# Column sums of the modulation, decay rates and an operand split in a two-block kernel

**Profiler page.** How to read it: one execution, slowest core, us unless ns; L and a number is a source line. 1 busy time by engine, 2 the same in 40 slices (tenths; PEclk the granted TensorE clock), 3 DMA queues, 4 the chain that set the end, 5 groups by cost and what they waited for, 6 DMA issues and landing times.

```text
span 3494.1 us, 38094 instructions
## 1 busy us (share of the span) xinstructions
PE 2382.4 (68%) x14750; PEld 2035.6 (58%) x14750; DVE 2875.2 (82%) x3467; ACT 1009.5 (29%) x1529; POOL 1259.2 (36%) x975
## 2 busy tenths in 40 slices
PE   8869999989899999999989899300044430003444
PEld 7859999988788888888989779200011110001111
DVE  7698867867886886887777857899999999998777
ACT  1404433434644544453565545100000000000000
POOL 6351101101110110110000000468866788887663
PEclk7779999989999999999999999655567665556777
DMA  9517968868796996896454245899999999999998
GB/s 362 211 25 284 343 241 297 328 242 286 263 324 242 325 326 240 316 324 210 157 170 133 83 159 188 326 383 427 427 427 427 407 427 425 427 427 427 427 427 346
DMA packets 223692, 1069.00 MB, mean 306 GB/s; under 512 B 24344, under 2 KB 30488, under 8 KB 157592
## 3 DMA queue, kind: packets, MB, share of 16 engines
q0 software_dynamic: 119808, 704.70, 50.6%
q1 hardware_dynamic: 103704, 361.87, 29.0%
HBM read 1062.80 MB, written 3.67 MB: 305 GB/s over the span
## 4 chain that ended last, share of the span: by engine, by line
PE 52%; DVE 18%; POOL 15%; DMA 9%; issue 4%; ACT 2%; DVEq 0%; SPq 0%; ACTq 0%
PE ps L593 52%; POOL wide L1734 6%; DMA wide<-in_up,idx_t 5%; DVE acts L2611 5%; POOL wide_b L1734 4%; POOL raws L1734 3%; DMA wide_b<-in_up,idx_t 2%; DVE wide L2539 1%; POOL a_acc L1734 1%; DMA a_raws<-in_ada 1%; DVE a_raws L2468 1%; DVE a_acc L1774 1%; DMA raws<-in_up,idx_t 1%; DVE a_raws L2465 1%; ACT acts L1274 1%
## 5 line engine op out<-in xcount | busy, mean ns | idle before, releaser
L593 PE MATMUL ps<-opa_both,w_hi 128*128 128x256 f32 (+1 forms) x5024 | 1153.8, 318 | 44.1 <-DVE opa_both L1833 23.9
L1750 DVE TENSOR_TENSOR raws_r<-raws,w_hi 128x1024 fp32r<-128x1024 f32 x607 | 729.2, 1224 | 286.0 <-ACT w_hi L1213 281.8
L593 PEld LDWEIGHTS ps<-opa_both,w_hi 128*128 128x128 f32 x5024 | 832.4, 194 | 107.2 <-issue 41.3
L593 PE MATMUL ps<-opa_both,raws_r 128*128 128x256 f32 x3152 | 883.4, 284 | 0.0
L1213 ACT ACTIVATE w_hi<-raws 128x1024 fp32r<-128x1024 f32 x607 | 637.8, 1057 | 710.8 <-PE ps L593 440.8
L593 PEld LDWEIGHTS ps<-opa_both,raws_r 128*128 128x128 f32 x3152 | 609.5, 193 | 7.4
L1649 POOL DMA_DIRECT2D a_raws<-in_ada x320 | 169.2, 529 | 1183.3 <-DVE a_acc L1774 925.8
L593 PE MATMUL ps<-opb_both,w_hi 128*128 128x512 f32 (+1 forms) x1952 | 578.3, 361 | 4.8 <-DVE opb_both L2434 4.8
L593 PE MATMUL ps<-opb_both,raws_r 128*128 128x256 f32 x1616 | 442.3, 282 | 0.0
L1774 DVE SCALAR_TENSOR_TENSOR a_acc<-a_raws,csil,a_acc 128x1024 f32<-128x1024 f32 x317 | 400.9, 1297 | 15.1 <-DMA a_raws<-in_ada 15.0
L593 PEld LDWEIGHTS ps<-opb_both,w_hi 128*128 128x128 f32 x1952 | 343.4, 190 | 57.2 <-DVE opb_both L2434 5.7
(11 more groups left out here) (438 smaller groups left out, 3411.1 us busy)
## 6 DMA issues: line engine op xcount, KB each, us to landing
raws<-in_w SPq DMA_DIRECT2D x607, 512.0 KB, 4.6
a_raws<-in_ada POOLq DMA_DIRECT2D x320, 512.0 KB, 5.8
a_raws<-in_ada SPq DMA_DIRECT2D x28, 512.0 KB, 8.5
raws<-in_ada SPq DMA_DIRECT2D x24, 512.0 KB, 9.5
acts<-in_ada SPq DMA_DIRECT2D x12, 512.0 KB, 7.8
x_res<-in_xT SPq DMA_DIRECT2D x1, 2048.0 KB, 12.6
out<-x_res SPq DMA_DIRECT2D x2, 1024.0 KB, 24.2
wide<-in_up,idx_t POOLq DMA_INDIRECT x109, 25.9
```

The source lines that it names most:

```text
L593: return nc.tensor.matmul(out, lhs, rhs, start=start, stop=stop)
L1750: TT(w_lo[p % RAW].rearrange("p b n -> p (b n)"), raw[p % RAW], w_hi[p % HI][:, :, :].rearrange("p b n -> p (b n)").bitcast(F32), ALU.subt ...
```

**Timings so far.**

| what | us |
|---|---|
| median of 3 runs (3488.05 to 3501.41) | 3496.19 |
| the profiled execution: its span | 3494.1 |
| TensorE busy, whole span | 2382.4 |
| VectorE busy, whole span | 2875.2 |
| TensorE busy from 868 to 1680 us (feed-forward; granted clock 0.97) | 795.57 of 812 |
| VectorE busy in the same stretch | 655.18 |
| the group of modulation sums in the merge, from 514.84 us | 11.31 |
| granted clock from 520 to 530 us | 0.50 |
| TensorE's wait for the low half of the merged operand, at 752.8 us | 9.3 |
| granted clock from 762.5 us to 768, 774, 780 and 786 us | 0.63, 0.67, 0.50, 0.70 |
| last group of modulation sums, from 1647.38 us | 10.68 |

**Reference program.**

```python
# both blocks: six vectors of 2048 from the condition, used as shift, scale and gate
mod = silu(c) @ w_ada + b_ada                      # [2048] @ [2048, 12288], once for each block
sh1, sc1, gt1, sh2, sc2, gt2 = split(mod, 6)
# block one
h = rms_norm(x, g) * (1 + sc1) + sh1
z = h @ w_in                                       # SSM input, q, k, v and two gates
merged = sigmoid(ga) * (y_ssm @ w_proj_ssm) + sigmoid(gb) * (y_attn @ w_proj_attn)
x = x + gt1 * (merged @ w_out)
x = x + gt2 * ffn(rms_norm(x) * (1 + sc2) + sh2)   # 2048 -> 8192 -> 2048
# block two (its recurrent branch uses softplus(-lam)), then a lookup of 128 rows a token
log_a = -8 * r * softplus(-lam)
out = x + gt2 * peer_ffn(...)
```

**Patch.** VectorE sums each accumulator along its rows in blocks of 32 columns with a reduction that turns blocks of 32x32 (`ada_fold`), so that 32 columns an accumulator are left, in four groups of partitions. TensorE adds those by matmuls with a constant `fold` of four stacked 32x32 identities (`fold_quarters`): four a group, of up to 32 moving columns, eight in the first group. The sums of groups 2 to 5 stand at other rounds: after round 5 of the output projection, and at the end of rounds 47, 95 and 143 instead of 48, 96 and behind the last; the reductions stand three rounds ahead of the end of a group. The decay rates are computed in rounds 7 and 10 of the merge, and the split of the merged operand is done in part in the merge's last round: three of four steps ahead of the last row.

```diff
--- before.py
+++ after.py
@@ -283,7 +283,7 @@
 
 CON = {}
 CON_N = (("ident", P), ("swap", P), ("rope_cos", T), ("rope_sin", T), ("causal", 3 * P), ("cmp_add", 2 * 16),
-         ("cmp_mul", 2 * 16), ("bucket", 384), ("iota16", 16))
+         ("cmp_mul", 2 * 16), ("bucket", 384), ("iota16", 16), ("fold", 32))
 
 
 def _consts():
@@ -353,6 +353,7 @@
     hot[32] = rel < 0
     put("bucket", hot)
     put("iota16", np.broadcast_to(np.arange(16, dtype=np.float32), (P, 16)))
+    put("fold", np.tile(np.eye(32, dtype=np.float32), (4, 1)))
     return out
 
 
@@ -383,6 +384,7 @@
         kcr = sb("kcr", [P, 2, 32])
         vcx = sb("vcx", [P, 32])
         cs = sb("cs", [P, 3, 16])
+        fold_t = sb("fold_t", [P, P])
         with ExitStack() as over:
             raws_r = over.enter_context(nc.sbuf_tensor("raws_r", [P, RAW, 8, P], F32R))
         w_lo = [raws_r[:, i, :, :] for i in range(RAW)]
@@ -645,8 +647,10 @@
                             half(i, 1)
                     if between:
                         between(j)
-                    if beat is not None and (beat + j) % BEATS == 0:
-                        ada_sums(2 + (beat + j) // BEATS)
+                    if beat == 0 and j == 5:
+                        ada_sums(2)
+                    if beat is not None and (beat + j) % BEATS == BEATS - 1:
+                        ada_sums(3 + (beat + j) // BEATS)
                     if sums and (j >= 5 if swapped else j >= 2):
                         for k in range(4) if swapped and j == 5 else (j - 2,):
                             sums(k)
@@ -671,15 +675,18 @@
 
                 return add
 
+            def fold_quarters(h0, n, first, last):
+
+                rows = fold_t[:, 32 * h0:32 * (h0 + n)].rearrange("p (j r) -> p r j", r=4)
+                for r in range(4):
+                    m = mm(ps[32 * r:32 * r + 32, 7, 8 * h0:8 * (h0 + n)], cst("fold"), rows[:, r, :], first, last)
+                return m
+
             def ada_sums(g):
 
-                pe.wait_ge(S["ada"], 64 * (g + 1) - len(ON_PE))
+                pe.wait_ge(S["adaf"], g + 2)
                 pe.wait_ge(S["adacol"], g)
-                for h in range(HALVES):
-                    for b in range(8):
-                        m = mm(ps[:, 7, 8 * h + b:8 * h + b + 1], a_acc[:, h, b * P:(b + 1) * P], ones[:, 0:1],
-                               True, True)
-                m.then_inc(S["adaps"], 1)
+                fold_quarters(0, HALVES, True, True).then_inc(S["adaps"], 1)
 
             def norm(n):
 
@@ -722,23 +729,16 @@
                                    csil[:, 0, k:k + 1], False, False)
                         m.then_inc(S["adan"], 1)
 
-            def pair_sums(h0, steps):
-
-                pe.wait_ge(S["ada"], steps)
-                for h in range(h0, h0 + 2):
-                    for b in range(8):
-                        m = mm(ps[:, 7, 8 * h + b:8 * h + b + 1], a_acc[:, h, b * P:(b + 1) * P], ones[:, 0:1],
-                               False, h == HALVES - 1 and b == 7)
-                return m
-
             mm(ps[:, 7, 0:32], ident, stat[:, 0, :], True, False)
             pe.wait_ge(S["csl"], 2)
             direct_steps(0, 8)
             norm(0)
             direct_steps(8, 44)
-            pair_sums(0, STEPS[31][1] if 31 not in ON_PE else STEPS[30][1])
+            pe.wait_ge(S["adaf"], 1)
+            fold_quarters(0, 2, False, False)
             direct_steps(44, 64)
-            pair_sums(2, BY_DVE).then_inc(S["adaps"], 1)
+            pe.wait_ge(S["adaf"], 2)
+            fold_quarters(2, 2, False, True).then_inc(S["adaps"], 1)
 
             def turn_b(j):
 
@@ -928,7 +928,6 @@
                 for g in range(2):
                     merge_term(n, g)
             wait_freed(pe, GRP["out"] - 2)
-            wait_freed(pe, GRP["out"] - 1)
             linear(PAN["out"], GRP["out"], opa, ready=("op", 16, 4), beat=0, swapped=True, sums=plain_sums(4),
                    both=opa_both)
             for q in range(4):
@@ -936,7 +935,6 @@
                        both=opa_both)
                 linear(PAN["ff"] + 64 * q + 32, GRP[f"ff2_{q}"], opb, ready=("hid", 16 * q, 1),
                        beat=32 + 32 * q, sums=double_sums(20) if q == 3 else None, both=opb_both)
-            ada_sums(5)
 
             linear(PAN["xr"], GRP["in2"], opa, 8, ready=("op", 28, 2), swapped=True)
 
@@ -1390,6 +1388,12 @@
             head_exp(7)
             split_to(PAN["merge"] + 5)
             take_probs(7)
+            def merged_high(j):
+
+                wait_freed(act, GRP["merge"] + 4 * j + 3)
+                s = slice(4 * j, 4 * j + 4)
+                nc.scalar.activation(opa_hi[:, s, :], tmp[:, s, :], ACT.Copy).then_inc(S["nh"], 1)
+
             for n in range(16):
                 base = PAN["merge"] + 6 * n
                 for g in range(2):
@@ -1399,11 +1403,11 @@
                         wait_freed(act, GRP["merge"] + n - 2)
                     nc.scalar.activation(sg[:, 2 * (n % 2) + g, :], ps[:, 4 * (n % 2) + g, 0:T],
                                          ACT.Sigmoid).then_inc(S["msig"], 1)
+                if n == 15:
+                    for j in range(3):
+                        merged_high(j)
                 split_to(base + 6 + AHEAD)
-            wait_freed(act, GRP["out"] - 1)
-            for j in range(4):
-                s = slice(4 * j, 4 * j + 4)
-                nc.scalar.activation(opa_hi[:, s, :], tmp[:, s, :], ACT.Copy).then_inc(S["nh"], 1)
+            merged_high(3)
             keep_up(PAN["out"], 16, True, square_row(GRP["out"]))
             root(2, rstd[:, 1, :], rstd[:, 0, :])
             operand(1, modcol(3))
@@ -1774,13 +1778,25 @@
                         ins = STT(a_acc[:, h, :], source, c, a_acc[:, h, :], ALU.mult, ALU.add)
                     ins.then_inc(S["ada"], 1)
 
+            def ada_fold(h0, n, steps):
+
+                dve.wait_ge(S["ada"], steps)
+                for h in range(h0, h0 + n):
+                    m = V.tensor_reduce(fold_t[:, 32 * h:32 * h + 32], a_acc[:, h, :].rearrange("p (b x) -> p b x", x=32),
+                                        AX.X, ALU.add, apply_transpose=True)
+                m.then_inc(S["adaf"], 1)
+
             def on_beat(b):
 
                 g, at = 3 + b // BEATS, b % BEATS
-                if at == 1:
+                if b == 0:
+                    ada_fold(0, HALVES, 64 * g - len(ON_PE))
+                if b == 6 or b and at == 0:
                     ada_cols(g - 1)
                 first, last = beat_ada(at)
                 ada_steps(64 * g + first, 64 * g + last)
+                if at == BEATS - 3:
+                    ada_fold(0, HALVES, 64 * (g + 1) - len(ON_PE))
 
             def ada_cols(g):
                 dve.wait_ge(S["adaps"], g + 1)
@@ -1839,16 +1855,12 @@
                 link(TS(mean, mean, -0.5, 1.5, ALU.mult, ALU.add))
                 link(TT(r, r, mean, ALU.mult))
 
-            ops = [8]
-
-            def operand_lo(src):
-
-                for j in range(4):
+            def operand_lo(j0, j1):
+
+                for j in range(j0, j1):
                     s = slice(4 * j, 4 * j + 4)
-                    dve.wait_ge(S["nh"], ops[0] + 1)
-                    TT(opa_lo[:, s, :], src[:, s, :], opa_hi[:, s, :].bitcast(F32), ALU.subtract).then_inc(S["op"], 1)
-                    ops[0] += 1
-
+                    dve.wait_ge(S["nh"], 8 + j + 1)
+                    TT(opa_lo[:, s, :], tmp[:, s, :], opa_hi[:, s, :].bitcast(F32), ALU.subtract).then_inc(S["op"], 1)
 
             V.memset(mix[32:33, 1, 0:8], NEG).then_inc(S["init"], 1)
             V.memset(stat[:, :, :], 0.0).then_inc(S["init"], 1)
@@ -1916,8 +1928,15 @@
             TT(par(FI), u, den, ALU.mult).then_inc(S["par"], 1)
 
             ada_steps(0, 16)
-            norm_rows(lambda j: ada_steps(16 + 4 * j, 20 + 4 * j))
+            def beside_norm(j):
+
+                ada_steps(16 + 4 * j, 20 + 4 * j)
+                if j == 3:
+                    ada_fold(0, 2, max(STEPS[q][1] for q in range(32) if q not in ON_PE))
+
+            norm_rows(beside_norm)
             ada_steps(48, 64)
+            ada_fold(2, 2, BY_DVE)
             rest_to(2)
             ada_cols(0)
             dve.wait_ge(S["adacol"], 1)
@@ -2090,6 +2109,28 @@
                 dve.wait_ge(S["pv"], UNITS + 2 * u + 2)
                 TS(acts[:, h, qs], ps[:, 2 + u % 2, 0:P], 1.0, None, ALU.mult).then_inc(S["ov"], 1)
 
+            room = kcr[:, :, :].rearrange("p a n -> p (a n)")
+            nl, e8, z8, s8, q8 = (room[:, 8 * i:8 * i + 8] for i in range(5))
+
+            def decay_rates(part):
+
+                if part == 0:
+                    link(TS(nl, col("lru_lam_2", 0, 8), -1.0, None, ALU.mult))
+                    link(TT(nl, nl, col("lru_lam_2", 0, 8), ALU.min))
+                    exp(e8, nl, [vcx[:, 8 * i:8 * i + 8] for i in range(4)])
+                else:
+                    link(TS(z8, e8, 2.0, None, ALU.add))
```

(38 more changed lines are left out.)

**Forecast.** TensorE was taken to set the time up to about 2205 us. Gains of 6 (start), 14 (merge group), 22 (transition) and two feed-forward 10s, less 6 (new matmuls) and 6 (late VectorE), gave 50 us: 3446 us, between 3428 and 3464.

**Effect.** New time over old: 0.9883, so faster.

The changed kernel takes 3457.76 us (median of 4 runs, 3452.93 to 3459.78) beside 3498.80 us before (4 runs): ratio 0.9883, 95% interval 0.9864 to 0.9901. It is 41 us faster; the two profiled executions span 3451.1 and 3494.1 us, 43.0 us apart.

What follows compares the result with a forecast made beforehand.

Steps and rivals of the forecast that it cites:

- its 50 us up to the gathers: Total gain forecast while TensorE sets the time, up to about 2205 us: 50 us.
- a group of sums costs more than its own time: Modulation sums on TensorE: 64 one-column records took 8.77 us and lowered the clock, so a group costs about 10 us.
- VectorE hides the reductions, and the new matmuls are short: Four VectorE reductions a group, some 1.2 us each, should hide; eight or so short TensorE records take about 1.2 us.
- a VectorE that runs late in the merge: Deduction in the merge: VectorE running late there takes about 6 us off the gain.
- 14 less 6: Merge: 14 us gained from its modulation group, less about 6 us for VectorE running late.
- The strongest way to a slower kernel: Transposing reduction costs say 10 us; 24 hold up the weight panels' low parts; time near 3540 us; slower 0.02.
- the wait behind the merge goes, with the low clock that follows: 22 us: End of merge: TensorE's 9.3 us wait and the following work at clocks 0.50 to 0.70 both go, about 22 us.
- 6 us won at the start would last: Start of the kernel, half group on the path to the first operand: 6 us gained, counted in the sum.
- what is taken off TensorE comes off the end: Up to about 2205 us TensorE works almost without a gap, so time taken off it comes off the end.

**Why the prediction was right, and where its sum was off.**

The kernel became 41 us faster (3498.80 to 3457.76 us) because TensorE, which sets the time up to the gathers (the start of the first row index for them), was rid of the one-column matmuls and of a wait at the end of the merge. By the traces 58.3 us were gained so, and 15.3 us of them lost in the gathers, whose tiles the new tile and constant had moved by 640 bytes in each partition. The forecast of 3446 us with 3428 to 3464 held, in part by luck: its 50 us up to the gathers were 8.3 too few, it had no loss behind them where 15.3 us came, and the two misses partly cancel.

**That a group of sums costs more than its own time.** Right. With 32 one-column matmuls (64 records) put back in each of four groups, and nothing else changed, the kernel took 45.2 us more, 11.3 us a group. The records take 9.78 us in one group, and the granted clock falls to 0.52 in it and is 0.63 behind it, though TensorE is busy throughout. The forecast had 10 us for each of the two groups in the feed-forward; from the norm ahead of it to the norm behind it 21.1 us were gained.

**That VectorE hides the reductions, and the new matmuls are short.** Right, but the sum paid too much for it. A reduction of 128x1024 takes 1.2 us, and eight records for the new sums 0.30 us where 1.2 were allowed, so that six groups cost about 2 us and not 6. TensorE waits for a reduction once, at the start. Another 6 us were taken off for a VectorE that runs late in the merge, so that the merge was to give 14 less 6; from its first to its last row it gave 9.9 us. With the decay rates and the split left behind the merge, the last row came 11.9 us earlier than before instead of 10.1, so that their place in the merge cost about 2 us. The two terms took off about 8 us too much. The strongest way to a slower kernel, a reduction of 10 us, did not happen.

**That the wait behind the merge goes, with the low clock that follows: 22 us.** Right in kind. From the last merged row to the norm behind the output projection 26.5 us were gained, a modulation group of 12.6 us among it, by the kernel with such groups put back. With only the decay rates and the split moved the kernel gained 13.4 us up to the gathers; with only the sums changed, 47.0; the sum is 60.4 against 58.3 for both.

**That 6 us won at the start would last.** This failed. TensorE had its sums of the first group 7 us earlier (at 112.5 instead of 119.5 us), but VectorE's program has two low parts of weight panels ahead of them: it took the sums at 116.06 us, while in the kernel before the same two had hidden behind TensorE's sums. The timeline of VectorE, the changed kernel first, then the kernel before:

```profile
112.03 4.10 DVE L1754 TENSOR_TENSOR raws_r<-raws,w_hi 128x1024 fp32r<-128x1024 f32 x2
116.06 0.18 DVE L1804 TENSOR_TENSOR mod<-ps,cols 128x32 f32<-128x32 f32 x1
```

```profile
112.42 4.27 DVE L1750 TENSOR_TENSOR raws_r<-raws,w_hi 128x1024 fp32r<-128x1024 f32 x2
119.58 0.19 DVE L1788 TENSOR_TENSOR mod<-ps,cols 128x32 f32<-128x32 f32 x1 [2.88 <-PE ps L593]
```

So 2.9 us were left at the first operand, and nothing at the merge (483.5 and 483.3 us). The other traces say the same: the first operand comes at 119.6 to 123.5 us in the four kernels with the old sums at the start and at 115.5 to 118.2 us in the four with the new ones, but the first merged row is added at 481.1 to 484.3 and at 481.9 to 484.4 us. Where the rest went between the two points stays open.

**That what is taken off TensorE comes off the end.** This step failed, by 15.3 us: the sum stopped at the gathers and took the last 1331 us as fixed. They grew to 1346.4 us, with the DMA engines busy all the time at 422 instead of 426 GB/s. With the room of the new tile and constant alone, unused, the kernel before lost 16.8 us by the medians (3515.91 against 3499.16), gather phase 1346.2 us. With the tile alone, 640 bytes wide like both together, it lost 14.9 us, so the longer constants in device memory are not the cause. With the tiles moved by 2048 bytes instead of 640 the changed kernel took 3439.82 us beside 3496.05, gather phase 1331.6 us. So the place of tiles on chip sets the pace of the gathers, and not the distance by itself: 640 bytes cost 15 us, 2048 none. In all five kernels with tiles moved by 640 bytes 31 to 33% of the packets of 8192 bytes take 309 ns, in the three others 99%, and the means are 315.5 to 315.9 and 311.9 to 312.3 ns. That it is a remainder that counts, and the place of the tiles that the rows land in and not of another that was moved with them, fits all this but is not shown.

By the program's own allotment, the tiles that take the gathered rows start at multiples of 256 bytes in a partition before the change and 128 bytes past one after it. The Trainium skill, DMA: Bandwidth & Descriptors, section How a descriptor splits into AXI transactions, says that a descriptor that does not start on a multiple of 256 bytes costs extra beats, its first transaction beginning at the boundary below; it tells that of reads. For a row of 8192 bytes an estimate by that page is 33 transactions with 260 beats instead of 32 with 256, 1.6% more. The traces show 1.1% more (phase 1331.1 to 1346.4 us, mean packet 312.3 to 315.6 ns), so they agree in direction, for what is written on chip. They do not show a fixed price for every packet: a third of the moved rows still take 309 ns, and the packets of 4096 bytes, which land in tiles moved just as far, keep a median of 159 ns in all eight kernels. No run here tries other remainders, so that 256 is the one that counts is not shown, and the mechanism stays open.

**What to carry to other kernels.**

Matmuls with one moving column cost twice here: their own time (9.78 us for 64 records), and a lower clock for the work behind them. Fold along the free dimension on an engine with time to spare first, and leave TensorE a few short ones. Look at what stands between the last tile of a stage and the first operand of the next: a chain that needs nothing of the stage belongs inside it. What an engine finishes earlier is won only if the next one takes it up earlier: at the start VectorE had other work ahead of it. A new small tile moves all that are allotted behind it: where a later phase is bound by DMA, compare its GB/s before and after, and pad the tile if the rate fell, as 1408 bytes more did here.

**What the runs showed of the hardware that was not expected.**

The pace of gathers into tiles moved by 640 bytes was 422 GB/s in five kernels (phase 1346.1 to 1347.9 us, the changed one and the one with the row sums alone among them) and 426 to 427 GB/s in three that were not moved or moved by 2048 bytes (1331.1 to 1332.0 us); the packets of 8192 bytes took 315.5 to 315.9 ns on average against 311.9 to 312.3, while those of 4096 bytes kept a median of 159 ns. The granted clock of TensorE fell to 0.50 to 0.52 (0.50 is 1.2 GHz) while it worked without a gap, in a group of one-column matmuls and just behind it. A VectorE reduction that also turns blocks of 32x32 took 1.20 us for 128x1024, no more than a subtraction of that size (1.22 us).
